# Cached values of the sample stage laid down in whole rows, denominators by matmuls of one column

### Which function is being tuned?

```python
h = _rmsnorm(xs, g_mix[l])
qa, ka, va, qb, kb, vb, qm, gates = _in_proj(h, w_in[l], b_gate[l])
oa, new_ak, new_av = _band_attn_sample(qa, ka, va, cache_a_k[l], cache_a_v[l], rel_bias[l])
kk = jnp.concatenate([cache_b_k[l].reshape(Bd, L, H_B, 2, DH_B), kb], axis=1)
vv = jnp.concatenate([cache_b_v[l], vb], axis=1)
ob = _diff_attend(qb, kk, vv, L + jnp.arange(T), jnp.arange(L + T), lam, slopes)
ob = _diff_out(ob, g_sub[l], lam_init)
om = _mem_attend(qm, cache_mem_k[l], cache_mem_v[l])
...
# in _diff_attend: s = q.k * 64**-0.5 - slope * |distance|; p = softmax(s) for both maps
a = (p[:, :, 0] - lam * p[:, :, 1]).astype(v.dtype)
return jnp.einsum('bhqk,bkhe->bqhe', a, v)
```

### Which lines change?

A tile's values are now laid down as 512 columns in a row, without a column of ones between the heads, in the memory of the same buffer; a pair of tiles comes by one transfer instead of two. The product with the values has 128 columns instead of 129, and a second matmul with the same weights and one column of ones (of the memory branch's buffer) gives the sum, into the same column of the result as before. The new keys of the step itself are handled as before.

```diff
+    vhome = vb[:, :, :, :].rearrange("p t h d -> p (t h d)")[:, 0:8192].rearrange("p (t c) -> p t c", c=512)
...
-        for t in range(2):
-            pool.e.dma_start(out=vb[:, h + t, :, 0:128], in_=vc[bb, (j + t) * 128:(j + t + 1) * 128, :].rearrange("p (h d) -> p h d", h=4)
-                             ).then_inc(*v.up_dma("vin%d" % (h + t), ("vin", 2 * p + t)))
+        pool.e.dma_start(out=vhome[:, h:h + 2, :], in_=vc[bb, j * 128:(j + 2) * 128, :].rearrange("(t p) c -> p t c", p=128)
+                         ).then_inc(*v.up_dma("vin%d" % (h // 2), ("vin", p)))
...
-            vv = vb[:, q % NHELD, :, :]
-            pe.wait_ge("vin", q)
+            vv = vhome[:, q % NHELD, :].rearrange("p (h d) -> p h d", h=4)
+            pe.wait_ge("vin", q // 2)
         pe.wait_ge("sp", i)
         for h in range(4):
+            if not new_keys(su, j):
+                c0 = (h % 2) * 129
+                pe.e.matmul(obank_s(su, h // 2)[0:M, c0:c0 + 128], lhsT=pS(w)[0:nk, h * M:(h + 1) * M], rhs=vv[0:nk, h, :],
+                            start=first and h % 2 == 0, stop=last, skip_group_check=True)
+                m = pe.e.matmul(obank_s(su, h // 2)[0:M, c0 + 128:c0 + 129], lhsT=pS(w)[0:nk, h * M:(h + 1) * M], rhs=mv[0:nk, 0, 0, 128:129],
+                                start=False, stop=last, skip_group_check=True)
+                continue
             m = pe.e.matmul(obank_s(su, h // 2)[0:M, (h % 2) * 129:(h % 2) * 129 + 129], lhsT=pS(w)[0:nk, h * M:(h + 1) * M], rhs=vv[0:nk, h, 0:129],
                             start=first and h % 2 == 0, stop=last, skip_group_check=True)
```

### What does the profiler show before the change?

How to read it: one execution, slowest core, us unless ns; L and a number is a source line. 1 busy time by engine, 2 the same in 40 slices (tenths; PEclk the granted TensorE clock), 3 DMA queues, 4 the chain that set the end, 5 groups by cost and what they waited for, 6 DMA issues and landing times.

```text
span 3078.1 us, 52582 instructions; the slowest of 8 cores (3037.7 to 3078.1 us)
## 1 busy us (share of the span) xinstructions
PE 2759.1 (90%) x17260; PEld 1393.2 (45%) x17260; DVE 1494.3 (49%) x2904; ACT 1254.6 (41%) x2246; POOL 506.1 (16%) x913
## 2 busy tenths in 40 slices
PE   6777899999999999999799999999999999995666
PEld 3333444444444444454345444444445454444554
DVE  2252546455453834465545555564547345552334
ACT  3232334433552356433333354335523464323732
POOL 1012101211012100211021101210031002321610
PEclk9878789999999999999999999999999999997878
DMA  8978867755125531456244523552254423689976
GB/s 222 219 136 178 186 207 144 206 176 200 66 86 192 178 141 66 163 173 199 76 149 174 200 73 122 195 185 91 81 201 164 134 69 129 189 194 235 144 170 220
DMA packets 133538, 487.38 MB, mean 158 GB/s; under 512 B 51276, under 2 KB 61820, under 8 KB 92028
## 3 DMA queue, kind: packets, MB, share of 16 engines
q1 hardware_dynamic: 53728, 355.69, 34.1%
q0 software_dynamic: 63552, 91.01, 18.3%
q10 hardware_dynamic: 15996, 37.32, 3.2%
HBM read 481.82 MB, written 81.35 MB: 183 GB/s over the span
## 4 chain that ended last, share of the span: by engine, by line
PE 74%; DMA 9%; DVE 8%; issue 4%; ACT 3%; POOL 1%; DVEq 0%; ACTq 0%; POOLq 0%; SPq 0%
PE ps L466 21%; PE ps L1507 20%; PE ps L474 8%; PE ps L864 8%; PE ps L949 5%; PE ps L928 3%; PE ps L866 2%; DMA s_kbT<-cbk 2%; PE ps L868 2%; DMA s_ring<-wslots 2%; PE ps L1565 2%; DMA s_ring<-wscr 2%; DVE s_wk L1064 1%; DMA pm_v<-s_stg 1%; PE ps L319 1%
## 5 line engine op out<-in xcount | busy, mean ns | idle before, releaser
L1507 PE MATMUL ps<-s_Q,s_ring 128*128 128x512 bf16 (+2 forms) x3552 | 667.9, 351 | 47.5 <-DVE s_Q L424 28.5
L466 PE MATMUL ps<-s_hT,s_ring 128*128 128x512 bf16 (+1 forms) x2784 | 578.5, 368 | 47.6 <-DMA s_ring<-wscr 19.7
L1507 PEld LDWEIGHTS ps<-s_Q,s_ring 128*128 128x128 bf16 x3552 | 342.1, 101 | 353.9 <-issue 98.3
L466 PEld LDWEIGHTS ps<-s_hT,s_ring 128*128 128x128 bf16 x2784 | 265.7, 101 | 346.3 <-issue 76.1
L1004 ACT ACTIVATE s_pT<-ps,s_biasB 128x1024 bf16<-128x1024 f32 (+1 forms) x320 | 279.0, 904 | 162.7 <-PE ps L928 162.0
L1449 DVE TENSOR_TENSOR s_wk<-ps,s_wk 128x512 f32<-128x512 f32 (+1 forms) x216 | 138.8, 647 | 344.8 <-PE ps L466 318.5
L864 PE MATMUL ps<-s_ring,s_U 128*128 128x512 bf16 x1136 | 277.0, 386 | 26.5 <-DVE s_xt L883 17.6
L1436 ACT ACTIVATE s_wk<-ps,s_bg 128x512 f32<-128x512 f32 (+1 forms) x216 | 139.0, 652 | 337.4 <-PE ps L466 330.4
L997 ACT ACTIVATE s_pT<-ps 128x1024 bf16<-128x1024 f32 (+3 forms) x256 | 180.9, 743 | 184.0 <-PE ps L928 164.9
L1592 ACT ACTIVATE s_abuf<-ps 128x512 f32<-128x512 f32 (+1 forms) x198 | 110.9, 560 | 335.2 <-PE ps L1507 335.1
L949 PE MATMUL ps<-s_vb,s_pT 128*128 128x129 bf16 x2176 | 190.1, 225 | 12.5 <-DVE s_wk L1064 6.5
(11 more groups left out here) (177 smaller groups left out, 3225.7 us busy)
## 6 DMA issues: line engine op xcount, KB each, us to landing
s_ring<-wscr SPq DMA_DIRECT2D x192, 1024.0 KB, 5.5
s_ring<-wscr SPq DMA_DIRECT2D x64, 1152.0 KB, 5.6
s_wk<-xp SPq DMA_DIRECT2D x56, 512.0 KB, 6.0
s_ring<-wslots POOLq DMA_DIRECT2D x26, 1024.0 KB, 11.8
wscr<-s_ring SPq DMA_DIRECT2D x18, 1024.0 KB, 8.5
s_xt<-xp POOLq DMA_DIRECT2D x32, 512.0 KB, 5.6
y_p<-s_xt ACTq DMA_DIRECT2D x32, 512.0 KB, 4.8
s_ring<-wscr SPq DMA_DIRECT2D x16, 768.0 KB, 4.4
```

What stands on the lines that cost most here:

```text
L466: m = pe.e.matmul(bk[:, 0:ncols], lhsT=wv[0:kpart, k, c0:c0 + 128], rhs=rhs(k), start=(k == 0), stop=(k == K - 1))
L1507: m = pe.e.matmul(bank(key)[:, c0:c1], lhsT=wv[:, k, (cc % 2) * 128:(cc % 2 + 1) * 128], rhs=hF[:, k, c0:c1], start=(k == 0), stop=(k == K ...
```

### How long did it take before?

| | us |
|---|---|
| median of 3 runs | 3072.85 |
| lowest and highest | 3070.76, 3077.86 |
| the profiled execution | 3079.15 |
| its span on the slowest core (core 5) | 3078.1 |
| spans of the 8 cores in it | 3037.7 to 3078.1 |
| TensorE busy in the span | 2759.1 (90%) |
| VectorE, ScalarE busy | 1494.3 (49%), 1254.6 (41%) |
| exponentials of the sample stage, first start | 2835.2 |

### Faster or slower?

New time over old: 0.9969, so close to no change.

The changed kernel takes 3062.03 us (median of 11 runs) against 3072.85 us (median of 11 runs in the same comparison); the ratio is 0.9969, 95% interval 0.9958 to 0.9980. That is 9.5 us less (0.0031 x 3072.85), between 6.1 and 12.9. A few executions, of either kernel, in which the cores of a die were slowed are left out of the ratio. The spans of the eight cores in the profiled executions average 3056.2 us before and 3049.2 us after.

What follows compares the result with a forecast made beforehand. Transfers were taken to bound the sample stage after its first tiles, the bound then going to ScalarE or just above. 21 us saved less 5 us on TensorE gave 16 us less: 3057 us, range 3044 to 3072.

Steps and rivals of the forecast that it cites:

- The bound: Sample stage: transfers pace it from about 2855 us; after the change ScalarE or just above, 1.2 to 1.45 us a tile.
- The saving: Sample stage, cached tiles: some 60 tiles at 0.35 us each, 21 us less.
- The price of a large packet: Queue 0: large converting packets cost 82 ns per KB, so a pair in whole rows needs 42 engine-us instead of 76.
- The occupancy: Queue 0 at 132.8% of 16 engines: a pair takes 2.0 us at that occupancy, 2.6 us at 100%.
- The number of tiles: Sample stage: some 60 tiles gain 0.35 us each; the first 16 cached tiles lie ready.
- the start of the transfer-bound stretch: Sample stage: transfers, not ScalarE's exponentials, set the pace from about 2855 us.
- The cost on TensorE: 304 one-column matmuls: 0.25 us more a tile, 0.45 at half clock; about 5 us shows outside branch B's full-clock tiles.
- The sum: Whole kernel: 21 us saved by transfers less 5 us on TensorE, 16 us less.
- The way to a slower kernel: Sample stage: TensorE takes over at half clock, 1.73 us a tile, 8 us lost, 3081 us; slower has chance 0.07.

### Why the time fell by 9.5 us and not by 16

**The cause.** The kernel is faster because the cached values come in packets of 1 KB instead of 256 bytes. With whole rows and still two transfers a pair the kernel took 0.9966 of the time before (0.9951 to 0.9981); with the second matmuls alone, and the packets of 256 bytes, 1.0001 (0.9990 to 1.0011). A packet of 256 bytes took 44 ns, 176 ns for 1 KB, against 118 for one of 1 KB. On queue 0 of the slowest core between 2860 and 2900 us the rate rose from 145 GB/s (5.80 MB in 40 us) to 157 (6.29 MB), and the part of the sample stage that runs branch B, 66 tiles, fell from 98.4 to 90.6 us, mean of eight cores. TensorE's waits for a tile of keys to land fell from 14.9 to 6.3 us on the slowest core.

The Trainium skill, "DMA: Bandwidth & Descriptors", section "Specifications", puts the least transfer for full line rate at 512 B. This case's trace agrees in direction: 1 KB cost 176 ns in packets that write 256 bytes (and read 512) and 105 to 118 in larger ones. The step is not sharp here: from 1 KB to 2 KB written the rate still rose from 157 to 164 GB/s.

**The bound, right.** The prediction said that the transfers pace the stage after the first tiles, that the packets of 256 bytes are dear, and that nothing outside the stage would change. All three held: the packet times above and the wait for keys show the first two, and a core came to its first exponential of the stage at 2817.9 us before and 2817.3 us after (means of eight). The prediction also said that the bound would go to ScalarE or stay just above it; it stayed with the transfers, with a DMA share of 1.14 and ScalarE idle about a quarter of each window in the second half.

**The saving, more than twice too large.** The prediction took 60 tiles x 0.35 us = 21 us. Both factors were off. The part fell by 7.8 us, or by 9.1 against the kernel with the second matmuls alone (99.7 us), which has their cost in it.

- *The price of a large packet.* It took 82 ns for 1 KB from the start of the kernel, where queue 0 had moved 13.14 MB. That stretch is a mixture: packets of 8 KB that convert from float32, 104 ns for 1 KB, and packets of 4 KB that do not, 47 ns. The average priced a conversion that it had diluted. Measured, a converting packet of 1 KB took 118 ns, so a pair of tiles needs 512 x 118 = 60 engine-us and not 42. Before it was 256 x 125 + 1024 x 44 = 77. The prediction had 76 there, although it put the packets of keys at 82 ns and those of values at 53: the second was what the first left of a measured total, so the two errors cancelled before the change and not after it.
- *The occupancy.* The prediction's lower figure for a pair kept the share, the packets' time over that of the 16 engines, at the 1.33 of before. It fell to 1.14: with small packets more of them are under way at a time. So 22% less packet time (77 to 60) gave only 8% more rate (145 to 157 GB/s). A tile's 0.262 MB come in 1.67 us instead of 1.81, 0.14 us less and not 0.35. (Over all eight cores, 30 to 70 us into the part, the rates average 143 and 157 GB/s, 0.16 us a tile.)
- *The number of tiles.* Only the cached tiles of branch B that do not lie ready at the start gain, 64 - 16 = 48. The tail, the exponentials of branches A and M, gained nothing (24.9 us before, 25.0 after): its 12 cached tiles take 2 us each, slower than the transfers, and it took 24.6 us too in the kernel that reads a bfloat16 source, where a pair of tiles lands in 3.4 us. 48 x 0.14 is 6.7 us, and 48 x 0.16 is 7.7; 7.8 to 9.1 were measured.
- The prediction put the start of the transfer-bound stretch at 2855 us. ScalarE ran almost without gaps until 2867 us, 27 tiles into the part, since the store of 16 tiles was used up only slowly. That has no weight in the sum by rates, but it was misread, and 60 tiles would have seemed too many at once.

**The cost on TensorE, too large.** The prediction charged 55 ns for a one-column matmul with its weight load, 0.25 us a tile at full clock and 0.45 at the half, and 5 us in the end. It had taken the spacing of matmuls of 128 columns as the price of a weight load. Measured, one costs some 25 ns at either clock, 0.1 us a tile. It also had the place wrong: nothing shows in the tail (24.7 us with the matmuls alone, 24.9 before), and what shows is at the start of branch B, which it took to be hidden behind ScalarE: the first 30 tiles took 37.1 us with the matmuls alone and 35.9 before. With the matmuls alone the kernel took 1.0001 of the time before, between 3.1 us less and 3.4 us more, so the term is about 1 us and not 5.

The Trainium skill, "TensorE: Matmul & The Clock Gate", section "Wait — 56ns, not 53.3ns?", states a floor of about 25 ns from start to start however few the columns. The trace agrees: 80 ns from head to head where it was 55.

**The sum.** 21 - 5 = 16 us was forecast. In the branch B part 9.1 - 1.3 = 7.8 us was measured (98.4 before, 99.7 with the matmuls alone, 90.6 after), in the whole 9.5 (6.1 to 12.9); the difference of 1.7 us is inside the interval. Two terms were each oversized and partly made up for each other, so the forecast of the time was nearer than its terms. The way to a slower kernel, TensorE taking over at the half clock, did not come: the second matmuls add less than half of what it supposed. The granted clock between 2900 and 2920 us was 0.77 before and 0.88 after; with the matmuls alone it fell to 0.71 between 2880 and 2900 us, and that kernel was no slower than before.

**What stays open.** With the cached tiles read from a bfloat16 source in 4 KB packets (its values mean nothing, it serves for its time) the branch B part took 82.6 us and TensorE waited for no tile. With packets of 2 KB that still convert it took 87.5 us. Whether the remaining price goes with the bytes read from HBM or with the conversion was not told apart; that a packet takes about 210 ns in both, with 4 KB read in each, speaks for the bytes read. The float32 source is read at twice the written rate, an estimate of 2 x 157 = 314 GB/s a core after the change and 2 x 164 = 328 with packets of 2 KB. The Trainium skill, "DMA: Bandwidth & Descriptors", section "Where 436 GB/s comes from", puts the HBM limit of one core at about 358 GB/s. No run here shows the read rate held at that figure, so that it is the limit is not shown.

### What carries over to other kernels?

When a layout in SBUF leaves room for a column between short pieces, look at what the pieces do to the transfer that fills it: here a column of ones every 128 cut each row into packets of 256 bytes, and giving the ones a matmul of their own, at 25 ns each on an engine with time to spare, cost about 1 us in all. Price a packet from packets of the same kind, converting or not and near in size, before taking a queue's average; and count only the tiles that wait for the transfer. A share of packet time over 1 is not a supply that stays constant: compare rates in GB/s.

### What was not expected of the hardware?

- Packet time and rate go apart: with values in 256 bytes the packets of queue 0 overlapped to a share of 1.33 of 16 engines, at 1 KB to 1.14, at 2 KB to 1.07, while the rate rose from 145 to 157 and 164 GB/s.
- A packet took about 210 ns both when it read 4 KB in float32 and wrote 2 KB, and when it read and wrote 4 KB of bfloat16: by the bytes read, about 52 ns for 1 KB in either case.
- The extra matmul cost 25 ns at full and at half clock alike, though one of 128 columns went from 55 to 107 ns.
